# Expert weights of a streamed mixture-of-experts layer: gate and up in one transfer of 4 MB with 32 KB rows

## The chip, the cores and the metric

The kernel runs on one core of one Trainium2 chip. The metric is the device time of one execution in microseconds. The kernel before takes 1163.14 us, the median of three runs (1161.4 to 1169.86).

## What is computed

A trunk of two layers over 256 tokens of width 1024, in float32. Layer A has stick-breaking attention, layer B has windowed grouped-query attention with sinks, and after each stands a hierarchical mixture of 4 groups with 8 experts, 2 experts for a token:

```python
def hierarchical_moe(x, w_group, b_group, w_router, b_router, w_gate, w_up, w_down):
    ...
    combine = (group_onehot[:, :, None] * exp_w[:, None, :]).astype(x.dtype)
    y = jnp.zeros_like(xt)
    for g in range(N_GROUPS):
        h = jax.nn.silu(jnp.einsum('td,edf->tef', xt, w_gate[g])) * jnp.einsum('td,edf->tef', xt, w_up[g])
        y = y + jnp.einsum('tef,efd->td', h * combine[:, g, :, None], w_down[g])
    return y.reshape(B, S, D)
```

An expert has a gate and an up matrix of 1024 x 512 and a down matrix of 512 x 1024: 6 MB in float32, and all 64 experts are read once, 403 MB of the 433 MB that the kernel moves.

## The kernel before, in words

**The ring.** All large weights pass through one SBUF tensor `ring` with 9 slots (`RING`) of 16 KB per partition, 2 MB each (`SLOT` is 4096 floats). Order of the transfers: 8 slots of layer A's attention weights, 96 slots of layer A's experts (4 groups of `SLOTS_GROUP` = 24), 5 slots of layer B's attention weights, 96 slots of layer B's experts. Inside a group, slot number s of 0 to 23 belongs to expert e = s // 3: s = 3e holds rows 0 to 511 (four blocks of 128) of gate and of up side by side, s = 3e+1 holds rows 512 to 1023 of both, and s = 3e+2 holds down. Below, s0 is the first expert slot of a layer, s9 the tenth, and s93, s94, s95 are the three of its last expert. `slot_m` gives the place in the ring: (s + FIRST) mod 9, counted anew in each group.

**Who loads.** SyncE issues every load in program order (`load`, L446 to 454), each a DMA of 128 rows, one to a partition. Before a load it waits on the one counter `freed`, until the earlier user of the place is done. A DMA raises `landed[b]` of its place by 16 when it is complete. The queue works in order, so a load that waits holds back all behind it.

**Who frees.** GpSimd raises `freed` by one, in order of the slots (`free`), after TensorE signalled: `gu_half` when it has done the first half of gate and up of an expert, `gu_psum` the second, `y_psum` down. In attention A a slot is freed after `v_psum`, `qk_psum` and `wo_psum`; in attention B after `kv_psum`, `q_psum` and `wo_psum`.

**TensorE in a group** (`group`, L1256 to 1335). It gathers the tokens of all 8 experts (L1274) for the first half of the width, runs `gate_up(0, 0)`, gathers the other half, runs `gate_up(0, 1)`. Then for each expert: `gate_up(e, 0)`, `gate_up(e, 1)` (L1286), a short chain over ScalarE (silu, L660), VectorE (product, L945), a transpose (L1320) and ScalarE (copy, L662), and the down product (L1330). Each half and each down waits for its own slot with `wait_m`. For the last expert of a group, `keep_warm` puts three idle matmuls (L1085) ahead of each of the three products. After experts 4 and 7 `combine` (L1262) adds four experts' rows into h. The trace counts each of these matmuls twice (two records).

**Layer starts.** The kernel's attention stages need TensorE for long and few weights. Meanwhile the ring fills with the first expert slots as attention slots are freed: s0 to s8 of layer A go to places 0 to 8; places 0 to 7 are those of the attention weights, place 8 is unused so far. In layer B the attention weights lie in places 6, 7, 8, 0, 1 and s0 goes to place 2 (`FIRST[1]` = 2).

Of the kernel before, what the change touches and what calls it, by code (L numbers as in the profile page):

```python
# [28 lines left out]
P = 128  # L29
SEQ, D = 256, 1024  # L30
T = SEQ // P
KD = D // P
# [6 lines left out]
NG, NE = 4, 8  # L39
EXP = NG * NE  # L40
NPAD = 8
NLOG = NPAD + EXP
FF = D // 2
CAP = 32
QUAD = P // CAP
RING = 9
SLOT = 4096
SLOTS_GROUP = 3 * NE
# [40 lines left out]
def in_slots(w, cols):  # L89


    w = np.asarray(w)[..., cols]
    k = w.shape[-2] // P
    return np.moveaxis(w.reshape(w.shape[:-2] + (k, P, w.shape[-1])), -3, -2)
# [24 lines left out]
def expert_slots(gate, up, down):  # L119


    both = np.stack([in_slots(gate, slice(None)), in_slots(up, slice(None))], 3)
    both = both.reshape(NG, NE, P, 2, 2, KD // 2, FF).transpose(0, 1, 4, 2, 3, 5, 6)
    last = in_slots(down, slice(None)).reshape(NG, NE, 1, P, SLOT)
    both = both.reshape(NG, NE, 2, P, SLOT)
    return np.concatenate([both, last], 2).reshape(NG * SLOTS_GROUP, P, SLOT)


def small_parameters(a_norm, ffn_norm, kv_norm, b_norm, w_group, w_router, b_group, b_router, sinks):
# [41 lines left out]
def build(nc, x, small_in, w_a, w_moe0, w_b, w_moe1, final_norm, out):  # L171
    w_moe = (w_moe0, w_moe1)
    ctx = ExitStack()
    with ctx:
# [6 lines left out]
        ring = sb("ring", [P, RING, SLOT])  # L181
# [104 lines left out]
        landed = [sem(f"landed{i}") for i in range(RING)]  # L286
# [79 lines left out]

        FIRST = (0, 2)

        def slot_a(i):
            return i
# [4 lines left out]
        def slot_m(layer, s):  # L377
            return (s + FIRST[layer]) % RING

        PER = [[sum(slot_m(l, s) == b for s in range(SLOTS_GROUP)) for b in range(RING)]  # L380
               for l in range(2)]
        IN_A = [sum(slot_a(i) == b for i in range(N_A)) for b in range(RING)]
        IN_B = [sum(slot_b(i) == b for i in range(N_B)) for b in range(RING)]

        def slot(b):
            return ring[:, b, :]
# [9 lines left out]
        def wait_m(eng, layer, s, its, lit):  # L396

            b = slot_m(layer, s)
            here = 16 * (IN_A[b] + layer * IN_B[b] + s // RING + 1)
            if layer == 0:  # L400
                eng.wait_ge(landed[b], lit * (16 * PER[0][b]) + here)
            else:
                eng.wait_ge(landed[b], its * (16 * PER[0][b]) + lit * (16 * PER[1][b]) + here)

# [38 lines left out]

        @block.sync
        def _(sp_):
            def load(b, src, its=0, used=0, n=SLOT):  # L446


                if isinstance(its, int):
                    if its * SLOTS_GROUP + used:  # L450
                        sp_.wait_ge(freed, its * SLOTS_GROUP + used)
                else:
                    sp_.wait_ge(freed, its * SLOTS_GROUP + used)
                sp_.dma_start(slot(b)[:, 0:n], src[:, 0:n]).then_inc(landed[b], 16)

            sp_.dma_start(h[:, 0, :], x[0, 0:P, :]).then_inc(x_in[0], 16)
            sp_.dma_start(par[:, 0:A_CONST], small_in[:, 0:A_CONST]).then_inc(const_in, 16)
            sp_.dma_start(h[:, 1, :], x[0, P:2 * P, :]).then_inc(x_in[1], 16)
            half = SLOT // 2
            sp_.dma_start(slot(0)[:, 0:half], w_a[0, :, 0:half]).then_inc(first_in, 16)  # L460
            sp_.dma_start(slot(0)[:, half:SLOT], w_a[0, :, half:SLOT]).then_inc(landed[0], 16)
            load(1, w_a[1])
            sp_.dma_start(par[:, A_CONST:N_SMALL], small_in[:, A_CONST:N_SMALL]).then_inc(params_in, 16)
            for i in range(2, N_A):
                load(slot_a(i), w_a[i])

            def load_group(layer, g, its, lit):

                def used(s):

                    ahead = N_A + layer * N_B
                    if s >= RING:
                        return ahead + s - RING + 1
                    if isinstance(lit, int):
                        if layer == 0:
                            return s + 1 if s < N_A else 0
                        return ahead + s - RING + 1
                    return ahead + 1 - SLOTS_GROUP + max(
                        i for i in range(SLOTS_GROUP) if slot_m(layer, i) == slot_m(layer, s))

                for s in range(SLOTS_GROUP):
                    src = w_moe[layer][bass.ds(g * SLOTS_GROUP + s, 1)].rearrange("a p n -> (a p) n")
                    load(slot_m(layer, s), src, its, used(s))

            def load_layer(layer, before):
                return passes(sp_, layer, before,
                              lambda g, its, lit: load_group(layer, g, its, lit), peel=True)

            n1 = load_layer(0, 0)
            its = sp_.snap(n1 * NG)  # L490
            for i in range(N_B):
                load(slot_b(i), w_b[i], its, N_A + i - RING + 1, KD * 256 if i == 0 else SLOT)
            load_layer(1, its)
            for i in range(2 * T):
                t, r = i // 2, slice(D // 2 * (i % 2), D // 2 * (i % 2 + 1))
                sp_.wait_ge(out_done, i + 1)
                sp_.dma_start(out[0, P * t:P * (t + 1), r], xn[:, t, r]).then_inc(stored, 16)
            sp_.wait_ge(stored, 16 * 2 * T)
# [580 lines left out]
        def _(pe):  # L1079
# [66 lines left out]
            for i in range(PAIRS + 3):  # L1146
                if i < PAIRS:
# [5 lines left out]
                    for j in range(2):  # L1153
                        for k in range(KD):
                            c0 = 256 * j + P * (m % 2)
                            last = MM(ps[:, m % 2, SEQ * j:SEQ * (j + 1)], w[:, k, c0:c0 + P], xT[:, k, :],  # L1156
                                      start=k == 0, stop=k == KD - 1)
# [8 lines left out]
                if 0 <= i - 1 < PAIRS:  # L1166
                    m = i - 1
                    b = m % 2
# [9 lines left out]
                    for z, r in heads:  # L1178
                        last = MM(z[:, SEQ:SEQ + P], kT[r, b, P:SEQ], qT[r, b, P:SEQ], start=False,
                                  stop=False, skip_group_check=True)  # L1180
# [5 lines left out]
                if 0 <= i - 2 < PAIRS:  # L1186
                    m = i - 2
                    b = m % 2
# [11 lines left out]
                if 0 <= i - 3 < PAIRS:  # L1200
                    m = i - 3
                    b = m % 2
# [26 lines left out]
            def moe(layer, before):  # L1229
# [35 lines left out]
                def group(g, it, lit):  # L1265
# [12 lines left out]
                    def gate_up(e, half):  # L1278

                        s = 3 * e + half  # L1280
                        wait_m(pe, layer, s, before, lit)
                        w = slot(slot_m(layer, s)).rearrange("p (u k f) -> p u k f", u=2, k=4)
                        for k in range(4):
                            for j in range(4):
                                kk = 4 * half + k
                                last = MM(ps[CAP * j:CAP * (j + 1), e % 2, 0:2 * P].rearrange(  # L1286
                                              "p (u f) -> p u f", u=2),
                                          xg[:, kk, CAP * e:CAP * (e + 1)],
                                          w[:, :, k, P * j:P * (j + 1)],
                                          start=kk == 0, stop=kk == KD - 1, skip_group_check=True)  # L1290
                        last.then_inc(gu_psum if half else gu_half, 1)
# [18 lines left out]
                    for e in range(NE):  # L1310
                        b = e % 2
# [176 lines left out]
```

## Time and profile before

| | us |
|---|---|
| median of 3 runs | 1163.14 |
| range of the runs | 1161.4 to 1169.86 |
| the profiled execution, own time | 1159.34 |
| its span | 1157.4 |
| TensorE busy | 870.0 (75%) |
| VectorE busy | 208.7 (18%) |
| ScalarE busy | 237.3 (21%) |
| DMA engines busy on the sync queue's packets | 88.6% of the span |
| idle of TensorE at L1286, ended by expert loads | 157.9 |
| idle of TensorE at L1330, ended by expert loads | 33.3 |

Times in the trace count from the start of the span. A busy share is an average over stages with different limits: attention stages in which the DMA engines idle, and expert stages in which they never do. The chain that ended last gives 49% of the span to expert loads and 42% to TensorE.

### The profile page before, as it was taken

How to read it: one execution, taken by the hardware profiler on the slowest of the kernel's cores; microseconds unless marked ns; L12 is line 12 of the kernel's file. 1: busy time of each engine (PE TensorE's matmuls, PEld its weight loads, DVE VectorE, ACT ScalarE, POOL GpSimd, SP SyncE). 2: the span in 40 equal slices, each digit the busy share in tenths (PEclk: the TensorE clock that was granted, in tenths of full speed). 3: DMA queues.
4: the chain of work that ended last, by engine and by line, in shares of the span. 5: the costliest groups of instructions: out<-in, count | busy, mean ns of one | idle time of the engine just before them, and what ended most of it. 6: DMA issues, size and time to landing. Idle time of an engine off the chain costs nothing.

```text
span 1157.4 us, 18602 instructions
## 1 busy us (share of the span) xinstructions
PE 870.0 (75%) x7870; PEld 480.2 (41%) x7870; DVE 208.7 (18%) x516; ACT 237.3 (21%) x547; POOL 18.4 (2%) x38
## 2 busy tenths in 40 slices
PE   8999998676667766775669998868765766586756
PEld 4788564243223422342235646434322432243323
DVE  1022331120012001110113522201110101120012
ACT  2165432012001200120012414102101120112011
POOL 0000000000000000000002000000000000000000
PEclk9999999989789978997899999989788988899689
DMA  9932169999999999999999715999999999999995
GB/s 386 429 123 87 59 241 409 427 428 430 428 428 430 428 428 429 429 428 429 429 427 425 292 73 216 429 425 431 428 428 429 429 428 427 431 428 428 430 426 225
DMA packets 30989, 432.78 MB, mean 374 GB/s; under 512 B 3440, under 2 KB 3568, under 8 KB 4592
## 3 DMA queue, kind: packets, MB, share of 16 engines
q1 hardware_dynamic: 30816, 431.85, 88.6%
q10 hardware_dynamic: 144, 0.52, 0.1%
q8 instruction: 21, 0.34, 0.1%
q14 instruction: 8, 0.07, 0.0%
HBM read 431.31 MB, written 1.05 MB: 374 GB/s over the span
## 4 chain that ended last, share of the span: by engine, by line
DMA 50%; PE 42%; ACT 3%; DVE 2%; issue 1%; DVEq 0%; ACTq 0%; SPq 0%; POOL 0%; POOLq 0%
DMA ring<-in_w_moe 49%; PE ps L1286 10%; PE ps L1274 5%; PE ps L1156 5%; PE ps L1141 5%; PE ps L1330 4%; PE ps L1262 3%; PE ps L1354 2%; PE ps L1116 2%; PE ps L1085 1%; ACT xT L652 1%; PE ps L1320 1%; PE ps L1235 1%; PE ps L1380 1%; PE ps L1417 1%
## 5 line engine op out<-in xcount | busy, mean ns | idle before, releaser
L1286 PE MATMUL ps<-ring,xT 128*32 128x256 f32 x4096 | 293.7, 438 | 164.4 <-DMA ring<-in_w_moe 157.9
L1286 PEld LDWEIGHTS ps<-ring,xT 128*32 128x32 f32 x4096 | 137.3, 122 | 310.7 <-DMA ring<-in_w_moe 205.8
L1330 PE MATMUL ps<-ring,scr 128*32 128x256 f32 x2048 | 147.5, 437 | 44.1 <-DMA ring<-in_w_moe 33.3
L1330 PEld LDWEIGHTS ps<-ring,scr 128*32 128x32 f32 x2048 | 72.9, 122 | 100.7 <-issue 36.4
L945 DVE TENSOR_TENSOR scr<-scr,ps 128x128 f32<-128x128 f32 x64 | 18.4, 288 | 508.2 <-ACT scr L660 508.2
L660 ACT ACTIVATE scr<-ps 128x128 f32<-128x128 f32 x64 | 17.8, 278 | 401.5 <-PE ps L1286 401.5
L952 DVE COPY scr<-ps 32x256 f32<-32x256 f32 x128 | 53.3, 416 | 229.5 <-PE ps L1330 228.6
L666 ACT ACTIVATE scr<-ps 32x256 f32<-32x256 f32 x128 | 48.2, 377 | 191.4 <-PE ps L1330 190.7
L1262 PE MATMUL ps<-scr 128*128 128x512 f32 x128 | 62.9, 624 | 8.2 <-ACT scr L666 8.2
L1274 PE MATMUL ps<-scr,xn 128*128 128x256 f32 x256 | 59.5, 386 | 9.7 <-DVE scr L929 9.7
L1141 PE MATMUL ps<-ring,oT 128*128 128x512 f32 x128 | 56.9, 596 | 0.0
L1156 PE MATMUL ps<-xT,ring 128*128 128x256 f32 x256 | 56.9, 381 | 0.0
L1274 PEld LDWEIGHTS ps<-scr,xn 128*128 128x128 f32 x256 | 45.7, 189 | 26.2 <-DVE scr L929 15.5
L1320 PE MATMUL ps<-par,scr 128*128 128x128 f32 x64 | 21.7, 340 | 40.2 <-DVE scr L945 40.2
L1156 PEld LDWEIGHTS ps<-xT,ring 128*128 128x128 f32 x256 | 48.2, 190 | 7.5 <-issue 1.2
L1085 PE MATMUL ps<-par 128*128 128x256 f32 x180 | 47.0, 399 | 2.9 <-ACT scr L662 2.9
L921 DVE TENSOR_TENSOR h<-h,ps 128x512 f32<-128x512 f32 x64 | 44.0, 688 | 25.4 <-PE ps L1262 25.4
L652 ACT ACTIVATE xT<-ps,par 128x256 f32<-128x256 f32 x64 | 30.3, 474 | 81.8 <-PE ps L1274 81.8
L1320 PEld LDWEIGHTS ps<-par,scr 128*128 128x128 f32 x64 | 9.2, 144 | 75.0 <-DVE scr L945 73.1
L1262 PEld LDWEIGHTS ps<-scr 128*128 128x128 f32 x128 | 20.7, 191 | 45.1 <-DVE h L921 21.0
L1085 PEld LDWEIGHTS ps<-par 128*128 128x128 f32 x180 | 32.5, 193 | 15.5 <-issue 7.7
L1141 PEld LDWEIGHTS ps<-ring,oT 128*128 128x128 f32 x128 | 23.6, 190 | 27.4 <-issue 27.4
(142 smaller groups left out, 509.2 us busy)
## 6 DMA issues: line engine op xcount, KB each, us to landing
ring<-in_w_moe SPq DMA_DIRECT2D x192, 2048.0 KB, 34.4
ring<-in_w_a SPq DMA_DIRECT2D x7, 2048.0 KB, 28.5
ring<-in_w_b SPq DMA_DIRECT2D x4, 2048.0 KB, 38.5
ring<-in_w_a SPq DMA_DIRECT2D x2, 1024.0 KB, 8.7
h<-in_x SPq DMA_DIRECT2D x2, 512.0 KB, 4.5
ring<-in_w_b SPq DMA_DIRECT2D x1, 1024.0 KB, 36.2
out<-xn SPq DMA_DIRECT2D x4, 256.0 KB, 2.1
par<-in_small SPq DMA_DIRECT2D x1, 768.0 KB, 15.5
```

The source lines that it names most:

```text
L652: nc.scalar.activation(xg[:, k, :], ps[:, 6 + k % 2, 0:NE * CAP], ACT.Copy, scale=gain[:, gi, k:k + 1]).then_inc(xg_done, 1)
L666: last = nc.scalar.activation(yq[r0:r0 + CAP, e // QUAD, 256 * c:256 * (c + 1)], ps[CAP * c:CAP * (c + 1), 2 + b, 0:256], ACT.Copy)
L921: V.tensor_tensor(h[:, t, r], h[:, t, r], ps[:, 6 + i % 2, :], ALU.add).then_inc(added[t], 1)
L952: last = V.tensor_copy(yq[r0:r0 + CAP, e // QUAD, 256 * c:256 * (c + 1)], ps[CAP * c:CAP * (c + 1), 2 + b, 0:256])
L1085: MM(ps[:, bank, 0:2 * P], ident, cst[:, 0:2 * P], start=True, stop=True)
L1141: last = MM(ps[:, WO_BANKS[layer][i], :], oT[:, m, P * t:P * (t + 1)], w[:, m, :], start=m == 0, stop=m == KD - 1)
L1156: last = MM(ps[:, m % 2, SEQ * j:SEQ * (j + 1)], w[:, k, c0:c0 + P], xT[:, k, :], start=k == 0, stop=k == KD - 1)
L1262: MM(ps[:, 6 + i % 2, :], selT[:, q, t, :], yq[:, q, 512 * half:512 * (half + 1)], start=True, stop=True).then_inc(comb_psum, 1)
L1274: last = MM(ps[:, 6 + k % 2, 0:NE * CAP], xn[:, t, P * k:P * (k + 1)], selg[:, t, :], start=t == 0, stop=t == T - 1)
L1286: last = MM(ps[CAP * j:CAP * (j + 1), e % 2, 0:2 * P].rearrange("p (u f) -> p u f", u=2), xg[:, kk, CAP * e:CAP * (e + 1)], w[:, :, k, P * ...
L1320: nc.tensor.transpose(ps[:, 4, 0:P], hact[:, b, :], ident).then_inc(ht_psum, 1)
L1330: last = MM(ps[CAP * c:CAP * (c + 1), 2 + b, 0:256], hT[:, b, CAP * j:CAP * (j + 1)], w[:, j, 256 * c:256 * (c + 1)], start=j == 0, stop=j ...
```

## The change

Gate and up of an expert travel as one DMA of 4 MB. In HBM the three slots of an expert now lie side by side in one row of 48 KB per partition (gate and up 32 KB, down 16 KB), where before each slot was a block of its own with rows of 16 KB. The DMA for gate and up writes two neighbouring places of the ring, with 32 KB for each partition; it waits until both are free, and only its first place counts the landing. Down stays a DMA of 2 MB, its rows of 16 KB now 48 KB apart in HBM. TensorE waits once per expert for gate and up. It still signals the two halves one by one. So that a pair never wraps around the ring's end, layer B's s0 moves to place 3 (`FIRST[1]` = 3).

```diff
     both = np.stack([in_slots(gate, slice(None)), in_slots(up, slice(None))], 3)
-    both = both.reshape(NG, NE, P, 2, 2, KD // 2, FF).transpose(0, 1, 4, 2, 3, 5, 6)
-    last = in_slots(down, slice(None)).reshape(NG, NE, 1, P, SLOT)
-    both = both.reshape(NG, NE, 2, P, SLOT)
-    return np.concatenate([both, last], 2).reshape(NG * SLOTS_GROUP, P, SLOT)
+    both = both.reshape(NG, NE, P, 2, 2, KD // 2, FF).transpose(0, 1, 2, 4, 3, 5, 6)
+    last = in_slots(down, slice(None)).reshape(NG, NE, P, SLOT)
+    return np.concatenate([both.reshape(NG, NE, P, 2 * SLOT), last], 3).reshape(EXP, P, 3 * SLOT)
...
-        FIRST = (0, 2)
+        FIRST = (0, 3)
...
+        def transfers_to(layer, b, before=SLOTS_GROUP):
+
+            return sum(slot_m(layer, s) == b for s in range(before) if s % 3 != 1)
+
+        PER = [[transfers_to(l, b) for b in range(RING)] for l in range(2)]
...
-            here = 16 * (IN_A[b] + layer * IN_B[b] + s // RING + 1)
+            here = 16 * (IN_A[b] + layer * IN_B[b] + transfers_to(layer, b, s) + 1)
...
-            def load(b, src, its=0, used=0, n=SLOT):
+            def load(b, src, its=0, used=0, n=SLOT, slots=1):
...
-                sp_.dma_start(slot(b)[:, 0:n], src[:, 0:n]).then_inc(landed[b], 16)
+                place = ring[:, b:b + slots, :].rearrange("p b n -> p (b n)")
+                sp_.dma_start(place[:, 0:n], src[:, 0:n]).then_inc(landed[b], 16)
...
-                        return ahead + s - RING + 1
+                        return ahead + min(s + 1, RING - 1) - RING + 1
...
-                for s in range(SLOTS_GROUP):
-                    src = w_moe[layer][bass.ds(g * SLOTS_GROUP + s, 1)].rearrange("a p n -> (a p) n")
-                    load(slot_m(layer, s), src, its, used(s))
+                for e in range(NE):
+                    src = w_moe[layer][bass.ds(g * NE + e, 1)].rearrange("a p n -> (a p) n")
+                    s = 3 * e
+                    load(slot_m(layer, s), src, its, max(used(s), used(s + 1)), 2 * SLOT, 2)
+                    s = 3 * e + 2
+                    load(slot_m(layer, s), src[:, 2 * SLOT:3 * SLOT], its, used(s))
...
                         s = 3 * e + half
-                        wait_m(pe, layer, s, before, lit)
+                        if half == 0:
+                            wait_m(pe, layer, s, before, lit)
```

On SyncE, at the start of layer A's expert loads, the rows before are these (`in_w_a` is attention A, `in_w_moe` the experts; a width of 4096 is one slot):

```order
L454 DMA ring<-in_w_a 128x4096 x6
L454 DMA ring<-in_w_moe 128x4096 [waits freed] x8
L454 DMA ring<-in_w_moe 128x4096
L454 DMA ring<-in_w_moe 128x4096 [waits freed] x15
```

and in the changed kernel these, for s0 to s11:

```order
L457 DMA ring<-in_w_a 128x4096 x6
L457 DMA ring<-in_w_moe 128x8192 [waits freed]
L457 DMA ring<-in_w_moe 128x4096 [waits freed]
L457 DMA ring<-in_w_moe 128x8192 [waits freed]
L457 DMA ring<-in_w_moe 128x4096 [waits freed]
L457 DMA ring<-in_w_moe 128x8192 [waits freed]
L457 DMA ring<-in_w_moe 128x4096
L457 DMA ring<-in_w_moe 128x8192 [waits freed]
L457 DMA ring<-in_w_moe 128x4096 [waits freed]
```

The one load without a wait is s8, which goes to the unused place. Behind it stood s9 alone, waiting for the first half of expert 0; now s9 and s10 stand there as one load that waits for both halves.

On TensorE, for the last expert of a group (L1085 are the idle matmuls of `keep_warm`, L1286 gate and up, L1330 down), the rows before:

```order
L1085 MATMUL ps<-par 128x256 x3
L1286 MATMUL ps<-ring,xT 32x256 [waits landed3]
L1286 MATMUL ps<-ring,xT 32x256 x15
L1085 MATMUL ps<-par 128x256 x3
L1286 MATMUL ps<-ring,xT 32x256 [waits landed4]
L1286 MATMUL ps<-ring,xT 32x256 x15
L1320 MATMUL ps<-par,scr 128x128 [waits hact_done]
L1085 MATMUL ps<-par 128x256 [waits y_dve,y_act,ht_done]
L1085 MATMUL ps<-par 128x256 x2
L1330 MATMUL ps<-ring,scr 32x256 [waits landed5]
```

and in the changed kernel, where the same instructions are L1091, L1293, L1327 and L1337:

```order
L1091 MATMUL ps<-par 128x256 x3
L1293 MATMUL ps<-ring,xT 32x256 [waits landed3]
L1293 MATMUL ps<-ring,xT 32x256 x15
L1091 MATMUL ps<-par 128x256 x3
L1293 MATMUL ps<-ring,xT 32x256 x16
L1327 MATMUL ps<-par,scr 128x128 [waits hact_done]
L1091 MATMUL ps<-par 128x256 [waits y_dve,y_act,ht_done]
L1091 MATMUL ps<-par 128x256 x2
L1337 MATMUL ps<-ring,scr 32x256 [waits landed5]
```

The wait ahead of the second half is gone. The first half, and the three idle matmuls between the halves, now stand behind the landing of both halves.

## Rows read from the trace of the kernel before

**Rows 1.** The page's 40 slices (28.9 us each).
```profile
DMA  9932169999999999999999715999999999999995
GB/s 386 429 123 87 59 241 409 427 428 430 428 428 430 428 428 429 429 428 429 429 427 425 292 73 216 429 425 431 428 428 429 429 428 427 431 428 428 430 426 225
```

**Rows 2.** Stretches: PE, PEld, DVE, ACT, POOL busy, granted clock, DMA share, GB/s.
```profile
204.00:604.00 400.00, 269.88 (x2888) 134.40 (x2887) 54.65 (x126) 56.89 (x144) 0.00 (x0) 0.88 1.01 428
...
725.00:1144.00 419.00, 289.53 (x3159) 146.06 (x3163) 57.71 (x134) 60.47 (x155) 0.00 (x0) 0.88 1.00 425
```

**Rows 3.** The DMA queue in 205:595 and in 600.3:602 (mostly 8 KB rows).
```profile
DMA packets 11467, 167.01 MB, mean 428 GB/s; under 512 B 1273, under 2 KB 1273, under 8 KB 1273
...
q1 hardware_dynamic: 11463, 166.96, 100.6%
...
DMA packets 94, 0.72 MB, mean 424 GB/s; under 512 B 14, under 2 KB 14, under 8 KB 14
...
q1 hardware_dynamic: 94, 0.72, 101.4%
```

**Rows 4.** Sync queue's issues (start, us) at the first layer's start.
```profile
152.95 0.33 SPq L454 DMA_DIRECT2D ring<-in_w_moe  x1
...
170.52 0.33 SPq L454 DMA_DIRECT2D ring<-in_w_moe  x1
...
176.67 0.33 SPq L454 DMA_DIRECT2D ring<-in_w_moe  x1
```

**Rows 5.** Median us to landing: issues of 170.52, 176.67, 718.14, 226.97.
```profile
ring<-in_w_moe SPq DMA_DIRECT2D x1, 2048.0 KB, 7.8
...
ring<-in_w_moe SPq DMA_DIRECT2D x1, 2048.0 KB, 8.5
...
ring<-in_w_moe SPq DMA_DIRECT2D x1, 2048.0 KB, 9.2
...
ring<-in_w_moe SPq DMA_DIRECT2D x1, 2048.0 KB, 27.1
```

**Rows 6.** TensorE in order of time, first layer's first experts.
```profile
168.48 1.93 PE L1286 MATMUL ps<-ring,xT 128*32 128x256 f32 x32 [0.65 <-ACT xT L652]
...
174.63 1.93 PE L1286 MATMUL ps<-ring,xT 128*32 128x256 f32 x32
...
193.40 3.64 PE L1286 MATMUL ps<-ring,xT 128*32 128x256 f32 x64
...
214.99 1.93 PE L1286 MATMUL ps<-ring,xT 128*32 128x256 f32 x32 [2.96 <-DMA ring<-in_w_moe]
```

**Rows 7.** Sync queue's issues and TensorE at the second layer's start.
```profile
643.13 0.33 SPq L454 DMA_DIRECT2D ring<-in_w_moe  x1
...
693.90 0.33 SPq L454 DMA_DIRECT2D ring<-in_w_moe  x1
...
718.14 0.33 SPq L454 DMA_DIRECT2D ring<-in_w_moe  x1
...
734.80 3.64 PE L1286 MATMUL ps<-ring,xT 128*32 128x256 f32 x64
```

**Rows 8.** Chain that ended last, around the first layer's last expert.
```profile
554.90 41.83 DMA ring<-in_w_moe
...
596.77 1.98 PE ps L1286 x32
...
601.68 1.97 PE ps L1330 x32
```

**Rows 9.** The same chain around the second layer's last expert.
```profile
1098.13 40.35 DMA ring<-in_w_moe
...
1143.44 1.93 PE ps L1330 x32
```

**Rows 10.** TensorE in order of time, near the first layer's last expert.
```profile
582.07 3.59 PE L1286 MATMUL ps<-ring,xT 128*32 128x256 f32 x32 [2.96 <-DMA ring<-in_w_moe]
...
588.95 1.56 PE L1085 MATMUL ps<-par 128*128 128x256 f32 x6
```

More of the change, by code:

```diff
@@ L378, in slot_m @@
             return (s + FIRST[layer]) % RING
-        PER = [[sum(slot_m(l, s) == b for s in range(SLOTS_GROUP)) for b in range(RING)]
-               for l in range(2)]
+        def transfers_to(layer, b, before=SLOTS_GROUP):
+            return sum(slot_m(layer, s) == b for s in range(before) if s % 3 != 1)
+        PER = [[transfers_to(l, b) for b in range(RING)] for l in range(2)]
         IN_A = [sum(slot_a(i) == b for i in range(N_A)) for b in range(RING)]
```

## The prediction

> **What bounds the kernel now.** I read the slices of the page first, since shares over the whole span mix stages. The DMA engines run at 425 to 431 GB/s for two long stretches, with a hole near the start and one near slice 24 [rows 1]. The table of stretches sharpens that: from 204 to 604 us and from 725 to 1144 us the DMA share is 1.01 and 1.00 at 428 and 425 GB/s, while TensorE is busy for 270 of 400 and 290 of 419 us [rows 2]. So each layer's expert stage is a stream that never pauses once it has started. Its length is bytes over rate: a slot of 2.097 MB takes 4.9 us at 428 GB/s, and an expert 14.7 us against about 7 us of TensorE work (three blocks of 1.93 us and a chain of 1.4: the wait for data left out).
>
> Four things can then move the end: the rate of the stream, the moment from which it never pauses again, what TensorE still has to do when the last slots have landed, and attention, which the change does not touch.
>
> **The stream's start, layer A.** Nine slots are loaded before the first expert runs; the last free places are filled from 152.95 on, then the queue waits for a freed slot. s9 is issued at 170.52, right after the first half of expert 0 (168.48 + 1.93), and s10 at 176.67, right after its second half (174.63 + 1.93) [rows 4, 6]. s9 lands 7.8 us after its issue, at 178.3; s10 after 8.5 us, at 185.2 [rows 5]. From 176.67 on the queue is never empty. The gather of 3.7 us between the two halves is what gives s9 its head start: nearly all of s9 moves in time in which the DMA engines have nothing else.
>
> In the changed kernel s9 and s10 are one load that waits for the second half, so it is issued at the same 176.67 and has 4 MB to move. A lone 2 MB takes 7.8 to 8.5 us, hence a lone 4 MB one slot more, 12.7 to 13.4 us: landed at 189.4 to 190.1 instead of 185.2. Everything behind it in the stream is as late. **Term 1: +4.2 to +4.9, taken +4.7.** TensorE reaches expert 3 only at 193.40 [rows 6], so the pair itself is awaited by nobody; experts 4 and later are, one after another. Earlier loads get coarser too, at no cost: s6 and s7 now go at 152.95 as a pair, land by about 166, and s8 by 171; they belong to expert 2, which runs in the 7 us before 193.40.
>
> **The stream's start, layer B.** The same, with one more coarsening before it. s4 waited only for the K/V weights' place; the pair s3, s4 now waits for the place of q weights as well, freed at 643.13, and place 2 stays empty until s8, last in order, gets it. That costs nothing as long as all nine slots are in before the first freed one. The last two places of attention B come free at 693.9 (s8 is issued then). From there a lone pair (12.9) and s8 (4.9) are in at 711.7, before the restart at 718.14 [rows 7]. Before, s10 was issued at 718.14 and landed 9.2 us later, at 727.3 [rows 5, 7]. Now a pair is issued there and lands after 12.9 (8.0 + 4.9) to 14.1 (9.2 + 4.9), at 731.0 to 732.2. **Term 2: +3.7 to +4.9, taken +4.3.** Expert 3 starts at 734.80 [rows 7], so again only the stream is late.
>
> **In the middle of a layer** I price the coarser waits at nothing. What covers them is the stock of issued loads. Where it is least, at a group's start, s0 of the next group is issued 27.1 us before it lands, at 226.97 [rows 5], because places are counted anew in each group and it only has to wait for s18. The pair now waits for s19, with s20 to s23 still to come: 19.6 us of transfers, less 4 to 7 us of TensorE work on s18 and s19. That leaves 12 us or more. Without it each pause would cost its own length, at six group starts.
>
> **The end of a layer.** Before, s94 lands at 596.73 (554.90 + 41.83) and the second half of the last expert starts at once. The chain and three idle matmuls bring the down product to 601.68, which is when s95 lands, 4.9 us behind s94. So the first half and the idle matmuls between the halves were hidden in the wait for s94. Layer B ends likewise: s94 lands at 1138.48 and down starts at 1143.44 [rows 8, 9]. In the changed kernel the pair lands when s94 would, and only then come the first half (1.93) and three idle matmuls (1.56) [rows 10] ahead of the second. Down starts 3.5 us later than it would, and combine, norm and the next attention, or the output, stand behind it. **Term 3: 2 x 3.5 = +7.0.** At the six other group ends the stream goes on meanwhile and hides it.
>
> **TensorE's clock** adds to this. Half clock is in this trace worth 3.6 instead of 1.93 us for a block: a block that began after 2.96 us of idle time took 3.59 [rows 10], another after the same idle time 1.93 [rows 6]. Before the pair of the last expert lands, TensorE idles up to 6 us (the idle matmuls end at 590.5, the pair lands near 596.7), longer than before any block now. So the first half may run at half clock, and the idle matmuls with it: 0 to 3.4 us for each layer. If the block before it was itself slow, the idle time shrinks to about 3 us and the clock is likelier full. **Term 4: taken 2 x 1.2 = +2.4, bounds 0 and +6.8.**
>
> **What the longer rows give.** The queue's packets are one row each. In 205:595, with 16 KB rows, 428 GB/s at a share of 100.6% are 425.4 GB/s for a full share; in 600.3:602, mostly 8 KB rows of attention B's first weights, 424 at 101.4% are 418.1 [rows 3]. For one of 16 engines that is 0.616 us for 16 KB and 0.313 for 8 KB, hence a fixed 0.01 us for a row. A row of 32 KB saves it once: 8 rows for an engine and pair, 0.09 us. The short window rounds coarsely and likely gives too much; I take 0.06. In the streams stand 29 pairs for each layer (experts 3 to 31). **Term 5: -58 x 0.06 = -3.5, bounds 0 (if 32 KB goes as two packets) and -5.2.**
>
> The Trainium skill has a harder bound for this ("DMA: Bandwidth & Descriptors", section "Where 436 GB/s comes from"): the SBUF ports cap a core at 435 GB/s. Were all that lies between 428 and 435 regained on the pairs, it would be 1.6% of 58 x 9.8 us, 9.1 us as an estimate, and the sum below would be +9.3 instead. The trace's 428 lies so near the cap that no row length can pay for the delays; no run so far shows how near to it 32 KB rows come.
>
> **The sum.** 4.7 + 4.3 + 7.0 + 2.4 - 3.5 = +14.9 us on 1159.34, the profiled execution's own time: 1174.2. That execution lies 3.8 us under the median of the runs, 1163.14, and against that median I expect **1178.0**. The bounds together give 4.2 + 3.7 + 7.0 - 5.2 = +9.7 and 4.9 + 4.9 + 7.0 + 6.8 = +23.6: 1172.8 to 1186.7.
>
> **Rivals** (times against the median, 1163.14).
> *Within 1% (a measurement of this kernel can hardly tell less, 11.6 us, from no change).* The clock stays full at both layer ends and the rows give their most: 4.5 + 4.0 + 7.0 + 0 - 5.2 = +10.3, 1173.4. For it: the clock was full for the last expert of both layers before. Against it: the idle time ahead of it doubles. Chance 0.18. By the skill's cap of 435 GB/s, fully reached, the sum of +9.3 would fall in this case too.
>
> *Strided reads are slower.* Rows lie 48 KB apart in HBM instead of 16. The place is both streams, 2 x 87 slots of 4.9 us, 853 us; each 1% of rate costs 8.5 us, so 2% with no saving on rows gives 14.9 + 3.5 + 17 = +35.4, 1198.5. Against it: the 8 KB rows of attention B's first weights lie 16 KB apart, with gaps as the new down rows have, and still moved at 424 GB/s [rows 3]. The Trainium skill warns of row pitches at large powers of two (the same page, "Latency and other measured facts"); 48 KB is none. Chance 0.06.
>
> *Faster.* The delays are as computed, but one larger DMA saves more than its rows: some cost of each transfer that packets do not show. It decides from 18.4 / 58 = 0.32 us a pair, 3.3% of 9.8 us; at 0.55 us a pair the sum is -13.5, 1149.6. Against it: the DMA share in the stream is already 1.01 [rows 2], so there is no gap between transfers for it to come from. Chance 0.03.
>
> *The pair's coarseness doesn't tell at the ends*, because TensorE's last blocks overlap something I overlook: 4.7 + 4.3 - 3.5 = +5.5, 1168.6. Against it: the chain runs through just these blocks [rows 8, 9]. Counted in the 0.18.
>
> **Chances and range.** Forecast 0.73, the others as given. Faster by over 1%: 0.03. Within 1%: 0.18. Slower by over 1%: 0.79. The range of 8 in 10 goes from 1170.0, which takes in most of the second case, to 1190.0, beyond the bounds of all terms for the spread of the runs; the strided reads are left out.
>
> **What the changed profile would show.** Term 1: the pair issued at 176.7 and landed near 190, the DMA share 1.00 from then. Term 2: all nine slots in before the restart near 726, a pair issued right after expert 0's second half. Term 3: after the last pair's landing two blocks of L1293 with L1091 between, down 8.4 us or more behind it, TensorE idle in between nowhere. Term 4: the first of these blocks 1.9 or 3.6 us. Term 5: a landing every 14.63 us for an expert instead of 14.68, packets of 32 KB. A rate below 425 GB/s in the streams, a pause in them, or a down product less than 7 us behind the last pair would make the prediction wrong.

## The result and the profile after

The changed kernel takes 1178.95 us (median of 4 runs, 1176.91 to 1185.17), the kernel before 1162.32 us beside it. The ratio is 1.0138 with a 95% interval of 1.0088 to 1.0188: slower by 1.4%. The forecast was 1178.0 us, 1170 to 1190. Single executions in which the chip was much slower (1242 to 1688 us) are left out of every ratio, but two medians further down hold one each: without it `pairs_third` is 1181.46 and `warm_first` 1177.49.

| | before | after |
|---|---|---|
| median | 1162.32 | 1178.95 |
| profiled execution, own time | 1159.34 | 1180.93 |
| its span | 1157.4 | 1179.1 |
| TensorE busy | 870.0 | 872.1 |
| idle of TensorE at gate and up, ended by loads | 157.9 | 201.0 |
| idle of TensorE at down, ended by loads | 33.3 | none among the groups shown |

The page of the changed kernel, DMA share and rate in 40 slices (29.5 us each), and the packets. They answer to [rows 1].

```profile
DMA  9913158999999999999997506999999999999993
GB/s 378 416 56 152 63 214 365 431 429 430 431 430 431 430 430 431 430 432 429 432 429 336 214 18 282 427 428 435 430 429 428 432 435 429 429 429 430 436 428 135
DMA packets 21773, 432.79 MB, mean 367 GB/s; under 512 B 2416, under 2 KB 2544, under 8 KB 3568
```

Both streams still run without a hole, and a little faster: 430 where 428 stood. The holes around them are wider. The number of packets fell from 30989 to 21773, by 9216: 64 x 128 = 8192 for data and 64 x 16 = 1024 of 4 bytes for counting a landing. So a row of 32 KB is one packet.

The same by stretches (length, then busy time of PE, PEld, DVE, ACT, POOL, then granted clock, DMA share, GB/s), with two short ones in stages that the change doesn't touch; [rows 2] has the streams of before. TensorE's clock has two levels here, 2.4 and 1.2 GHz; a granted clock of 0.68 is the mean of a stretch that had part of its time at half clock.

```profile
10.00:20.00 10.00, 9.47 (x22) 5.10 (x23) 1.76 (x3) 1.14 (x4) 0.00 (x0) 0.68 1.02 435
214.00:606.00 392.00, 258.24 (x2812) 131.28 (x2811) 53.77 (x123) 55.72 (x140) 0.00 (x0) 0.87 1.00 430
748.00:1157.00 409.00, 271.76 (x2972) 137.90 (x2967) 56.00 (x129) 58.05 (x147) 0.00 (x0) 0.87 1.00 430
709.00:716.00 7.00, 7.00 (x25) 6.10 (x25) 3.61 (x30) 3.50 (x5) 0.00 (x0) 0.52 1.01 419
```

The share of 1.00 through both streams shows that no coarser wait paused them.

The sync queue's issue of the pair s9, s10 in each layer (start, us), answering to [rows 4, 7]:

```profile
179.82 0.33 SPq L457 DMA_DIRECT2D ring<-in_w_moe  x1
...
731.09 0.33 SPq L457 DMA_DIRECT2D ring<-in_w_moe  x1
```

its time to landing (size, us), answering to [rows 5]:

```profile
ring<-in_w_moe SPq DMA_DIRECT2D x1, 4096.0 KB, 13.4
...
ring<-in_w_moe SPq DMA_DIRECT2D x1, 4096.0 KB, 13.6
```

and TensorE's two halves of expert 0 in layer A, and the second half in layer B, answering to [rows 6] (start, us; in brackets the idle time before and what ended it):

```profile
171.63 1.94 PE L1293 MATMUL ps<-ring,xT 128*32 128x256 f32 x32 [0.65 <-ACT xT L658]
...
177.78 1.93 PE L1293 MATMUL ps<-ring,xT 128*32 128x256 f32 x32
...
729.04 1.93 PE L1293 MATMUL ps<-ring,xT 128*32 128x256 f32 x32
```

In each layer the pair goes out right after the second half (177.78 + 1.93, and 729.04 + 1.93), as s10 did before. It lands 13.4 and 13.6 us later, where s10 took 8.5 and 9.2. In the other traces a pair took 13.3 to 13.6 us there and an s10 whose s9 had gone out 6 us ahead of it 8.3 to 8.9, so the 9.2 of layer B before is on the high side.

The chain that ended last around layer A's last expert (start, length), answering to [rows 8]:

```profile
564.42 38.00 DMA ring<-in_w_moe
...
602.46 2.77 PE ps L1293 x32
605.24 2.29 PE ps L1091 x6
607.53 1.91 PE ps L1293 x32
...
612.37 1.91 PE ps L1337 x32
```

and around layer B's, answering to [rows 9]:

```profile
1116.77 37.41 DMA ring<-in_w_moe
...
1154.22 3.64 PE ps L1293 x32
1157.86 2.46 PE ps L1091 x6
...
1165.16 1.91 PE ps L1337 x32
```

The pair lands at 602.42 and 1154.18. Behind it stand the first half (2.77 and 3.64 us), idle matmuls (2.29 and 2.46), the second half. Down starts 9.95 and 10.98 us behind the landing. Before, it started 4.95 us behind that of s94.

From these points the difference of the two spans, 21.7 us, can be followed, to rounding:

| stretch | before | after | difference |
|---|---|---|---|
| start to the issue of s10 or the pair, layer A | 176.67 | 179.82 | +3.2 |
| issue to landing | 8.5 | 13.4 | +4.9 |
| that landing to the landing of s94, layer A | 411.6 | 409.2 | -2.4 |
| s94 to down of the last expert | 4.95 | 9.95 | +5.0 |
| from there to the issue of s10 or the pair, layer B | 116.5 | 118.7 | +2.3 |
| issue to landing | 9.2 | 13.6 | +4.4 |
| that landing to the landing of s94, layer B | 411.1 | 409.5 | -1.6 |
| s94 to the end of the span | 18.9 | 24.9 | +6.0 |

The first and the fifth line are attention, which the change leaves alone. In both the granted clock differs. The same two stretches in the kernel before (same columns; 698:705 is the same work as 709:716 of after):

```profile
10.00:20.00 10.00, 9.80 (x29) 4.92 (x30) 1.44 (x3) 1.14 (x4) 0.00 (x0) 1.00 1.02 436
698.00:705.00 7.00, 6.11 (x40) 4.98 (x38) 4.61 (x37) 3.82 (x5) 0.18 (x1) 1.00 0.55 225
```

1.00 and 1.00, where the execution profiled after has 0.68 and 0.52. Half clock, and 0.3 us of a later input, make 5.4 of the 21.7 us there. It is no part of the change: `halves_apart`, which has the old waits and sizes, shows half clock at both places too (last section). Without it the difference is 16.3 us. The other two traces of the changed kernel give 16.3 and 17.8 us when the six lines that aren't attention are added up in the same way.

Attention differs between executions by more than the clock, too. In `halves_apart`, the chain at layer B's K/V projection (L1430 there) reads:

```profile
614.83 2.18 PE ps L1430 x9
617.01 3.91 issue
620.92 6.81 PE ps L1430 x23
```

and the queue that brings in the program's instructions has, in 618:619.7:

```profile
q8 instruction: 1, 0.02, 4.1%
```

TensorE stands still for 3.91 us between two matmuls, waiting for no other engine and no weights. This one packet of 16 KB starts at 618.5 and takes 1.1 us, and TensorE goes on 1.3 us behind its end. Ten of the fourteen traces have such a pause at this place, of 1.6 to 5.4 us, and it depends on the execution and not on the program: the first trace of the changed kernel has none and its other two have 3.91 and 4.18, `e37_single` has none and `e37_again` 3.57. In all ten TensorE goes on 1.2 to 1.5 us behind the end of that packet, and in the four without a pause it had ended 0.7 to 1.3 us behind the projection's first matmul (4.8 us behind it in `halves_apart`). So the pause is a wait for late instructions; why they come late in one execution and not in another is open. The two executions compared in the table are both without it. With half clock it makes the fifth line of the table anything from 116.5 to 125.3 us long.

### The profile page after: what moved, and what is told of

Read it like the earlier page. It is cut to its first block, busy times and chain, and to the rows that moved or that the text cites. A ratio compares the mean times of both kernels' runs of the same rounds, so it can differ in the third digit from the quotient of the medians.

```text
span 1179.1 us, 18378 instructions
## 1 busy us (share of the span) xinstructions
PE 872.1 (74%) x7870; PEld 487.1 (41%) x7870; DVE 208.6 (18%) x516; ACT 237.0 (20%) x547; POOL 18.4 (2%) x38
## 2 busy tenths in 40 slices
DMA packets 21773, 432.79 MB, mean 367 GB/s; under 512 B 2416, under 2 KB 2544, under 8 KB 3568
## 4 chain that ended last, share of the span: by engine, by line
DMA 48%; PE 46%; ACT 3%; DVE 2%; issue 1%; DVEq 0%; ACTq 0%; SPq 0%; POOL 0%; POOLq 0%
DMA ring<-in_w_moe 47%; PE ps L1293 13%; PE ps L1280 5%; PE ps L1162 5%; PE ps L1147 4%; PE ps L1091 3%; PE ps L1268 3%; PE ps L1337 3%; PE ps L1122 2%; PE ps L1361 2%; PE ps L1241 1%; ACT xT L658 1%; PE ps L1387 1%; PE ps L1424 1%; PE ps L1202 1%
## 5 line engine op out<-in xcount | busy, mean ns | idle before, releaser
L1293 PE MATMUL ps<-ring,xT 128*32 128x256 f32 x4096 | 311.1, 467 | 207.4 <-DMA ring<-in_w_moe 201.0
L1293 PEld LDWEIGHTS ps<-ring,xT 128*32 128x32 f32 x4096 | 149.6, 133 | 359.5 <-DMA ring<-in_w_moe 221.6
L1337 PE MATMUL ps<-ring,scr 128*32 128x256 f32 x2048 | 123.8, 382 | 21.4 <-ACT scr L668 21.4
L1337 PEld LDWEIGHTS ps<-ring,scr 128*32 128x32 f32 x2048 | 60.4, 110 | 70.3 <-ACT scr L668 27.5
L1091 PE MATMUL ps<-par 128*128 128x256 f32 x180 | 53.6, 443 | 2.9 <-ACT scr L668 2.9
L1327 PE MATMUL ps<-par,scr 128*128 128x128 f32 x64 | 20.6, 322 | 40.4 <-DVE scr L951 40.4
L1091 PEld LDWEIGHTS ps<-par 128*128 128x128 f32 x180 | 37.3, 221 | 19.0 <-issue 9.5
L1327 PEld LDWEIGHTS ps<-par,scr 128*128 128x128 f32 x64 | 8.9, 139 | 69.2 <-DVE scr L951 67.3
```

The costliest lines, as they stand in the source:

```text
L1091: MM(ps[:, bank, 0:2 * P], ident, cst[:, 0:2 * P], start=True, stop=True)
L1327: nc.tensor.transpose(ps[:, 4, 0:P], hact[:, b, :], ident).then_inc(ht_psum, 1)
L1337: last = MM(ps[CAP * c:CAP * (c + 1), 2 + b, 0:256], hT[:, b, CAP * j:CAP * (j + 1)], w[:, j, 256 * c:256 * (c + 1)], start=j == 0, stop=j ...
```

## The experiments

The kernel before took 1164.5, 1164.1 and 1164.5 us in the three sessions, each on another chip. Where a step between two kernels is given in us below, it is the difference of their ratios times 1163; its uncertainty, from the two intervals, is 4 to 6 us.

| kernel | median | ratio to before | interval |
|---|---|---|---|
| halves_apart | 1164.26 | 0.9988 | 0.9965 to 1.001 |
| te_waits_both | 1172.87 | 1.0063 | 1.0037 to 1.0089 |
| both_waits_2mb | 1183.4 | 1.0154 | 1.012 to 1.0188 |
| pairs_again (the changed kernel) | 1176.6 | 1.0089 | 1.0062 to 1.0117 |
| e3_single | 1169.01 | 1.0056 | 1.0024 to 1.0088 |
| e37_single | 1159.94 | 0.9961 | 0.9937 to 0.9984 |
| warm_first | 1177.9 | 1.0103 | 1.0056 to 1.015 |
| warm_long | 1174.15 | 1.0089 | 1.0062 to 1.0115 |
| pairs_third (the changed kernel) | 1182.27 | 1.0138 | 1.0097 to 1.0179 |
| warm_long_again | 1172.7 | 1.0073 | 1.0043 to 1.0102 |
| e7_single | 1170.61 | 1.0059 | 1.0034 to 1.0083 |
| e37_again | 1160.38 | 0.9971 | 0.9944 to 0.9997 |

The first four rows are one session and form a ladder in which each rung adds one part of the change.

### First rung: the layout alone

```diff
+        SINGLE = (0, 1, 2, 3, 4, 5, 6, 7)
...
-            return sum(slot_m(layer, s) == b for s in range(before) if s % 3 != 1)
+            return sum(slot_m(layer, s) == b for s in range(before) if s % 3 != 1 or s // 3 in SINGLE)
...
-                    load(slot_m(layer, s), src, its, max(used(s), used(s + 1)), 2 * SLOT, 2)
+                    if e in SINGLE:
+                        load(slot_m(layer, s), src, its, used(s))
+                        load(slot_m(layer, s + 1), src[:, SLOT:2 * SLOT], its, used(s + 1))
+                    else:
+                        load(slot_m(layer, s), src, its, max(used(s), used(s + 1)), 2 * SLOT, 2)
...
-                        if half == 0:
+                        if half == 0 or e in SINGLE:
                             wait_m(pe, layer, s, before, lit)
```

> The changed kernel with the two halves of gate and up loaded as two DMAs of 2 MB again, each with its own wait for its place, its own landing and its own wait on TensorE. What stays of the change: the layout in HBM with rows 48 KB apart, and layer B's first place 3. My theory says that neither costs anything: 1160 to 1165 us, as the kernel before, a landing every 4.89 us in the streams. The rival (strided reads are slower) says at least 1% on 853 us of streams: 1171 or more, landings over 4.94 us apart.

Measured: level with the kernel before, 0.9988. Its streams, by stretches:

```profile
210.00:600.00 390.00, 260.19 (x2822) 131.47 (x2824) 51.98 (x121) 55.83 (x140) 0.00 (x0) 0.89 1.01 428
750.00:1150.00 400.00, 269.41 (x2938) 135.58 (x2941) 54.90 (x126) 57.14 (x144) 0.00 (x0) 0.89 1.01 428
```

428 GB/s in both, as in the first line of [rows 2] (the 425 of its second is taken from the restart on; before, 750:1140 has 428 as well). Rows of 16 KB that lie 48 KB apart are read at the rate of rows that lie end to end. The rival of strided reads is out, and a cost of moving layer B's first slot to place 3 would have to be under 1 us by the traces (layer B's stream, from s10's landing to that of s94, is 411.7 us here and was 411.1) and under about 3 us by the ratio.

### Second rung: TensorE waits for both halves

```diff
-                        if half == 0 or e in SINGLE:
+                        if half == 0:
                             wait_m(pe, layer, s, before, lit)
+                            if e in SINGLE:
+                                wait_m(pe, layer, s + 1, before, lit)
```

> As halves_apart, but TensorE waits for the landing of both halves before it runs the first. Only the ends of the two layers should show it: 3.5 us each for a block and three idle matmuls that were hidden, and by the trace of the changed kernel 1.5 and 2.5 us more for half clock there: +11 us against halves_apart, down product 9 to 11 us behind the landing of s94 instead of 5. The rival (the ends overlap with something and coarse waits of TensorE don't tell) says within 3 us of halves_apart.

Measured: +0.75% over the first rung, 8.7 us; 11 were expected. The chain at the end of layer B:

```profile
1112.69 38.63 DMA ring<-in_w_moe
...
1151.46 3.47 PE ps L1301 x32
1154.93 1.49 PE ps L1097 x6
1156.42 1.91 PE ps L1301 x32
...
1161.27 1.91 PE ps L1345 x32
```

s94 lands at 1151.32, down starts at 1161.27: 9.95 us, 5.0 more than before. In layer A it is 9.8 us, 4.8 more. The first half ran partly at half clock (3.47 us), the idle matmuls between the halves at full clock (1.49), which is the 1 us between this end and that of the changed kernel. The mechanism is as forecast and the size about what two ends of 5.0 give. That the ends overlap with something else is refuted (it asked for less than 3 us).

### Third rung: both transfers wait for both places

```diff
-                        load(slot_m(layer, s), src, its, used(s))
-                        load(slot_m(layer, s + 1), src[:, SLOT:2 * SLOT], its, used(s + 1))
+                        load(slot_m(layer, s), src, its, max(used(s), used(s + 1)))
+                        load(slot_m(layer, s + 1), src[:, SLOT:2 * SLOT], its, max(used(s), used(s + 1)))
```

> As te_waits_both, but each of the two DMAs of 2 MB is issued only when both places are free. My theory: the streams restart with one slot more to move, +4.9 us for each layer, so 9 to 10 us over te_waits_both and about 20 us over the kernel before; s10 lands 12.7 to 13.4 us behind the end of expert 0's second half, where it was 8.5. The rival (the early issue of s9 is hidden anyway) says within 2 us of te_waits_both.

Measured: +0.91% over the second rung, 10.6 us with an uncertainty of some 5, where 9 to 10 were expected; over the kernel before it is 17.9 us, where about 20 were. The issue of s10 in layer A:

```profile
179.14 0.43 SPq L459 DMA_DIRECT2D ring<-in_w_moe  x1
```

and its time to landing:

```profile
ring<-in_w_moe SPq DMA_DIRECT2D x1, 2048.0 KB, 13.2
```

s10 now takes 13.2 us instead of 8.5, since s9 goes out only 0.4 us ahead of it (178.77). The early issue of s9 was worth its whole transfer, 4.9 us.

### Fourth rung: one transfer with rows of 32 KB

> The changed kernel once more, on the same chip as the three others. It differs from both_waits_2mb only in that the two DMAs are one with rows of 32 KB. My theory: 0.09 us saved for each of 58 pairs in the streams, 5 us under both_waits_2mb, so 15 to 17 us over the kernel before. The rival (length of rows is nothing, or two DMAs back to back cost a gap of their own) says 0, or more than 8 us.

> The changed kernel again, as the base for the three others on the same chip. So far it was 0.9% and 1.4% over the kernel before; I expect 1.0 to 1.3% again, 1175 to 1179 us.

Measured: 1.0089 and, in the third session, 1.0138; the first is -0.65% against the third rung, 7.6 us, with an interval of about 5 us to either side; 5 were expected. Against the kernel before it is 10.4 us, where 15 to 17 were expected, and the third session's 16.0 us (1182.27) is above the 1175 to 1179 us expected there: the step between the same two kernels differs by 5.7 us between sessions, which no expectation allowed for. The trace is the finer measure here. The stream of layer A in the third rung and in the fourth, same columns as above:

```profile
215.00:600.00 385.00, 252.78 (x2777) 136.06 (x2775) 53.50 (x123) 55.80 (x140) 0.00 (x0) 0.88 1.01 428
```

```profile
215.00:600.00 385.00, 253.21 (x2775) 128.79 (x2774) 52.97 (x122) 55.82 (x140) 0.00 (x0) 0.87 1.00 430
```

428 against 430 GB/s. The queue's packets of the changed kernel, in 214:604, to be read beside [rows 3]:

```profile
DMA packets 7681, 167.84 MB, mean 430 GB/s; under 512 B 848, under 2 KB 848, under 8 KB 848
...
q1 hardware_dynamic: 7679, 167.81, 100.3%
```

A full share moves 430 / 1.003 = 428.7 GB/s here, 425.4 with 16 KB rows, 0.8% more. In the table of the first section the two streams are 2.4 and 1.6 us shorter, 4.0 us for the 56 pairs between those landings, 0.07 us each. This is the firmest number here: the same stretch is 411.1 to 411.7 us long in all eight layers of the four kernels with 2 MB transfers (before, and the first three rungs), and 409.2 to 409.7 in all six of the three traces of the changed kernel. No run has one transfer of 4 MB with rows of 16 KB, so longer rows and fewer DMAs aren't told apart by an experiment. But the time of the packets alone fell by 0.8% for each byte, and the stream by 0.5%, so nothing is left that fewer DMAs would have to explain.

### Undoing the start alone, the end alone, and both

`e3_single` is `SINGLE = (3,)` in the first diff, `e7_single` is `(7,)`, `e37_single` is `(3, 7)`. All other experts keep their pair.

> The changed kernel, but gate and up of expert 3 of each group (the first load after the nine that fill the ring) go as two DMAs of 2 MB, each with its own waits. My theory: both streams restart after the first half of expert 0 as before, so 9 us under the changed kernel, less 8 x 0.08 us for the rows; s10 lands about 8.5 us after expert 0's second half, not 13.3. Against the kernel before: +4 to +7 us, which is the ends less the longer rows. If the coarse waits of all other pairs cost something too, less than 6 us come back.

Measured: 1.0056. The changed kernel stood at 1.0138, 1.0089 and 1.0138 in three sessions, 1.0122 on average, so 7.7 us come back, where 8.4 were expected. That figure is loose, since the changed kernel wasn't run beside `e3_single`: against its three measurements one by one it is 9.5, 3.8 and 9.5 us. s10's time to landing in layer A:

```profile
ring<-in_w_moe SPq DMA_DIRECT2D x1, 2048.0 KB, 8.7
```

8.7 us; before the change it was 8.5.

> The changed kernel with expert 7's halves loaded and awaited one by one: the ends are as before the change, the starts coarse as in the changed kernel. My theory: 11 us under pairs_third less 8 x 0.08 for the rows, so about level with the kernel before (+9 for the starts, -4 for rows: +3 to +6 us). The rival says that starts and ends are not apart: less than 6 us come back.

Measured: 1.0059, 9.2 us under pairs_third of the same session, where 11 were expected, and 6.9 over the kernel before, where 3 to 6 were. The end of layer B in its chain:

```profile
1115.89 37.94 DMA ring<-in_w_moe
...
1158.79 1.92 PE ps L1343 x32
```

s94 lands at 1153.83 and down starts at 1158.79, 4.96 us behind, exactly as before the change.

> As e3_single, and expert 7 of each group (the last to land in a layer) has its two halves apart as well; pairs stay for 6 of 8 experts. My theory: both ends are as before again (down product 5 us behind the landing of s94) and 44 of the 58 pairs in the streams keep their 0.08 us: 3 to 4 us under the kernel before, about 1160 where that is 1164. The rival (something else of the pairs costs time as well, or a mix of sizes gives the gain away) says level with the kernel before or slower.

> Experts 3 and 7 apart, six pairs of eight: the best kernel so far. My theory: 0.3 to 0.4% under the kernel before again, about 4 us, and 18 to 19 us under pairs_third, the sum of what e3_single and e7_single give back.

Measured: 0.9961 and 0.9971, both intervals below 1. This is faster than the kernel before by 0.3 to 0.4%, 4 us, and than the changed kernel by 18 us (19.4 within the third session). Its end of layer B and its two streams:

```profile
1098.07 37.20 DMA ring<-in_w_moe
...
1135.32 1.98 PE ps L1299 x32
...
1140.23 1.94 PE ps L1343 x32
```

```profile
210.00:595.00 385.00, 255.19 (x2784) 129.31 (x2788) 50.57 (x118) 54.99 (x138) 0.00 (x0) 0.86 1.00 430
735.00:1138.00 403.00, 267.54 (x2992) 135.76 (x2983) 55.47 (x128) 57.58 (x146) 0.00 (x0) 0.87 1.00 429
```

Down starts 4.96 us behind s94 (1135.27 to 1140.23), and the streams run at 430 and 429 GB/s. Within one session each, `e37_single` lies 11.0 us under `e3_single`, which is the price of the ends, and `e37_again` 10.2 us under `e7_single`, which is that of the starts. The two losses are apart, one at the start and one at the end of each layer, and the gain of the longer rows remains once both are mended.

### The idle matmuls and the clock

```diff
                             keep_warm(e, 0)
+                            keep_warm(e, 1)
                             gate_up(e, 0)
-                            keep_warm(e, 1)
```

is `warm_first`; `warm_long` and `warm_long_again` also have `WARM_LAST = (8, 2, 3)` in place of `(3, 3, 3)`.

> The changed kernel with the three idle matmuls that stand between the halves of the last expert of a group moved ahead of its first half, where TensorE waits for the pair. My theory: 1.56 to 2.5 us less at each layer's end, 3 to 5 us under the changed kernel; down 7 to 9 us behind the pair's landing instead of 10 to 11. The rival (they are hidden between the halves) says no change.

> As warm_first, but ten idle matmuls ahead of the last pair's first half instead of six, 5.2 us of them at full clock, to fill nearly all of the wait. If half clock there is what made the ends of the changed kernel 5.0 and 6.0 us later than before instead of 3.5, this takes it away: the first half runs in 1.93 us in both layers, down 6.9 us behind the pair's landing, 1 to 3 us under warm_first. If the clock has another cause, no change or, where the idle matmuls run into the landing, up to 1 us more.

> The kernel with ten idle matmuls ahead of the last pair's first half, none between the halves but two ahead of it included. In its trace down began 6.6 us behind the pair's landing in both layers, against 9.8 and 11.0 in the changed kernel's: if that reaches the end, 7 us under pairs_third. On another day the two medians lay only 2.5 us apart. If ends are not what the time hangs on, within 3 us.

Measured: 1.0103 for `warm_first`, which can't be told from the changed kernel. 1.0089 and 1.0073 for `warm_long`; in the session that has both, it lies 7.6 us under pairs_third, with 6 to either side, where 7 were expected, but against pairs_again of another session it shows nothing. As times these runs are inconclusive, because what differs from execution to execution (the clock and the pause in attention, last section) is as large as what they are to show. The chains are plain. The end of layer B, `warm_first`:

```profile
1116.57 37.87 DMA ring<-in_w_moe
...
1154.48 3.71 PE ps L1293 x64
...
1161.11 1.91 PE ps L1337 x32
```

and `warm_long`:

```profile
1113.56 37.85 DMA ring<-in_w_moe
...
1151.45 3.71 PE ps L1293 x64
...
1158.09 1.91 PE ps L1337 x32
```

With nothing between them the two halves take 3.71 us in both. Down starts 6.7 and 6.7 us behind the pair (1154.43 to 1161.11, 1151.41 to 1158.09), where the changed kernel took 10.98. In layer A of `warm_first` the two halves took 5.17 us after 2.8 us of idle time, in `warm_long` 3.66 after 1.6 us. `warm_long_again` has 3.66 us and down 6.7 us behind the pair in both layers. So half clock behind the wait is what made these ends longer by more than 3.5 us: in all six ends of the changed kernel's three traces the first half took 2.77 to 3.64 us, with ten idle matmuls ahead both halves together took 3.66 in four ends of four, with six in one of two. What is left of the end is 6.7 us: 3.7 for the halves, 1.4 for the chain, 1.56 for the idle matmuls ahead of down. That is still 1.7 more than with the halves apart.

## Why the prediction was right

**Term 1, layer A's start, +4.7:** 4.9 by the two landings, and 8.6 to 8.9 us again as soon as expert 3's halves go apart. **Term 2, layer B's start, +4.3:** 4.4; by s10 in the other traces, 8.3 to 8.8 us, it would be nearer to 5. Together the third rung prices them at 10.6 us, the trace at 9.3. The reason given, that s9 had moved in time in which the DMA engines had nothing else, stands: with both halves apart only for expert 3 and nothing else changed, s10 lands as early as before.

**The middle at nothing:** right, share 1.00 through both streams, and the other pairs of `e37_single` cost nothing.

**Term 3, the ends, +7.0, and term 4, the clock, +2.4:** together 9.4 forecast, 5.0 + 6.0 = 11.0 in the trace. The order of work behind the landing is as forecast. The step that was mis-sized is term 4: half clock cost 4.0 us in that execution, not 2.4, because it took in the first half (2.77 and 3.64 us instead of 1.93) and reached into the idle matmuls behind it (2.29 and 2.46 instead of 1.56) in both layers; in the trace of the second rung it cost 2.8 (4.8 + 5.0 for the ends). It lay inside its bounds. The thought that a slow block before shortens the idle time and saves the clock failed in part: in layer A the block before was slow and the idle time 3.5 us, and still the first half took 2.77.

**Term 5, the rows, -3.5:** 4.0 in the trace, 0.07 us for a pair where 0.06 was taken. The fixed cost of a row, worked out from 8 KB and 16 KB rows, carried to 32 KB. The Trainium skill gives 435 GB/s as the cap of the SBUF ports ("DMA: Bandwidth & Descriptors", "Where 436 GB/s comes from"). The streams don't contradict it: 430 GB/s at a share of 1.00 is nearer to it and not over it, and the 436 of 10:20 stands at a share of 1.02.

**The sum:** 14.9 forecast; 4.9 + 4.4 + 11.0 - 4.0 = 16.3 traced, and 16.6 by the medians. That the median came within 1 us of the forecast is luck: by the ratios the three sessions give 16.0, 10.4 and 16.0 us, and the terms were off by up to 1.6. The rivals: no change within 1% is not borne out in the first measurement nor in the third; the second, 1.0089, lies just inside 1%, so the chance given to it was not idle. Strided reads are refuted by the first rung. That one larger DMA saves far more than its rows is refuted by the streams: 0.07 us a pair, where that rival needed over 0.32. That the ends overlap is refuted by the second rung.

## What to carry to other kernels

When a stream of transfers is bound by its rate and never pauses, what a coarser transfer costs lies at its two ends: where the stream starts, it delays the restart by the part that could have gone ahead, and where it stops, it puts work behind the last landing that used to lie ahead of it. Price these by the size of one transfer and by the work on it, and compare with what longer rows give per transfer, here 0.07 us of 9.8. Then use the large transfers only in the middle: leaving two experts of eight fine-grained turned a loss of 0.9 to 1.4% into a gain of 0.3 to 0.4%. This is one kernel; that the rule holds for others isn't shown.

## What the runs showed of the hardware

Half clock came at moments that the program doesn't explain. In 10:20 us, in which every kernel here does the same work, the granted clock was 1.00 in the profiled execution before and 0.68 in that of the changed kernel; `halves_apart` has 0.83 there, and `e37_single`, the fastest, has 1.00 while `e37_again`, the same program, has 0.68. It falls in the same way in some executions during the routing of layer B, as in 709:716 above; `halves_apart` was at half clock for 6.8 us from 707 on, `e3_single` not at all there. The instructions ahead were the same each time, and the idle time ahead doesn't sort the cases either: ahead of its matmuls at 10.2 us TensorE had idled 1.98 us in the kernel before, which then ran at full clock, and 1.98 us ahead of those at 10.4 us in `e37_again`, which then ran at half. One such stretch costs 1.5 to 3 us.

The pause in layer B's K/V projection, 1.6 to 5.4 us in ten traces of fourteen, ends each time 1.2 to 1.5 us behind a packet of 16 KB on the instruction queue. It is the larger part of what differs between executions. Together they make the way from layer A's last down product to the issue of s10 or of the pair in layer B 116.5 to 125.3 us long, 0.8% of the whole, so the times of two single executions can't be compared more finely than that.

A DMA of 2 MB into an idle queue took 7.8 and 8.1 us in the kernel before, and 7.2 to 7.4 in the kernels with the new layout that send s9 alone; one of 4 MB took 13.3 to 13.6. That is 2.3 to 3.2 and 3.5 to 3.9 us beyond the bytes at the full rate. In a busy queue none of that shows: the share in the streams is 1.00 to 1.01. Reading rows 48 KB apart cost nothing against rows end to end.
